# A second home in SBUF for seven of an expert's twelve weight units, with copies by ScalarE and VectorE, in a float32 mixture-of-experts layer

**Profile.** The page is one execution under the profiler, slowest core; times in us unless marked ns, Lnnn a source line. Parts: engine busy times, 40 slices in busy tenths (PEclk is TensorE's granted clock), DMA queues, the critical chain, the costliest instruction groups (busy, mean ns, idle before and its releaser), DMA issues.

```text
span 1759.0 us, 19137 instructions
## 1 busy us (share of the span) xinstructions
PE 1487.0 (85%) x6866; PEld 583.3 (33%) x6867; DVE 498.4 (28%) x1042; ACT 214.2 (12%) x516; POOL 146.4 (8%) x167
## 2 busy tenths in 40 slices
PE   0899999967989789997789777799979899987970
PEld 0475545534323223332223222233323233322320
DVE  3555757565111112111112111122112112211216
ACT  1212324321000000000000000000000000000001
POOL 1000000040000000000000000000000000000003
PEclk9999998975999999999999999999999999999995
DMA  9415521512989988899989999983998880999106
GB/s 300 178 49 195 212 102 42 181 67 106 359 305 407 407 331 308 310 375 405 408 328 401 405 407 405 407 330 102 407 407 310 342 310 24 354 405 407 63 18 238
DMA packets 175319, 488.97 MB, mean 278 GB/s; under 512 B 46624, under 2 KB 49696, under 8 KB 175040
## 3 DMA queue, kind: packets, MB, share of 16 engines
q1 hardware_dynamic: 133568, 441.49, 65.0%
q0 software_dynamic: 32176, 34.29, 6.0%
q10 hardware_dynamic: 9552, 12.89, 2.2%
HBM read 471.67 MB, written 16.79 MB: 278 GB/s over the span
## 4 chain that ended last, share of the span: by engine, by line
PE 36%; SPq 35%; DMA 9%; DVE 5%; issue 3%; ACT 1%; POOLq 0%; POOL 0%; ACTq 0%; DVEq 0%
SPq L422 34%; PE bank L1398 16%; PE bank L1409 8%; DMA wring<-in_expert_w_down_dram 7%; PE bank L1311 3%; PE bank L1201 2%; DVE resid L1126 1%; DMA x_rows<-h_rows,ids 1%; PE bank L1230 1%; PE bank L1416 1%; PE bank L1287 1%; PE bank L1350 1%; PE bank L1254 1%; PE bank L1389 1%; PE bank L1459 1%
## 5 line engine op out<-in xcount | busy, mean ns | idle before, releaser
L1398 PE MATMUL bank<-wring,xT 128*64 128x512 f32 x3072 | 711.6, 600 | 101.2 <-DMA wring<-in_expert_w_gate_up_dram 101.0
L1398 PEld LDWEIGHTS bank<-wring,xT 128*64 128x64 f32 x3072 | 205.1, 137 | 546.2 <-issue 323.4
L1409 PE MATMUL bank<-wring,aT 128*64 128x512 f32 x1536 | 358.2, 599 | 32.2 <-DMA wring<-in_expert_w_down_dram 32.2
L1096 DVE TENSOR_SCALAR lin<-bank 128x256 f32<-128x256 f32 x96 | 40.8, 425 | 682.2 <-ACT sig L719 682.2
L1409 PEld LDWEIGHTS bank<-wring,aT 128*64 128x64 f32 x1536 | 102.4, 136 | 242.6 <-issue 185.1
L525 POOL DMA_DIRECT2D y_slots<-y_row x48 | 40.8, 851 | 1130.9 <-DVE y_row L1109 1069.1
L719 ACT ACTIVATE sig<-bank 128x256 f32<-128x256 f32 x96 | 36.9, 384 | 747.9 <-PE bank L1398 747.9
L1201 PE MATMUL bank<-hT,ring 128*128 128x512 f32 x208 | 95.1, 614 | 1.2 <-DVE hT L810 1.2
L724 ACT COPY aT<-bank 128x256 f32<-128x256 f32 x96 | 35.8, 372 | 417.5 <-PE bank L1416 417.5
L1109 DVE TENSOR_TENSOR y_row<-bank,gate_row 128x512 f32<-128x512 f32 x48 | 33.2, 692 | 176.1 <-PE bank L1409 176.1
L501 POOL DMA_INDIRECT x_rows<-h_rows,ids x49 | 53.6, 1094 | 95.6 <-DVE ids L998 50.8
(11 more groups left out here) (243 smaller groups left out, 944.3 us busy)
## 6 DMA issues: line engine op xcount, KB each, us to landing
wring<-in_expert_w_gate_up_dram SPq DMA_DIRECT2D x256, 1024.0 KB, 18.4
wring<-in_expert_w_down_dram SPq DMA_DIRECT2D x128, 1024.0 KB, 19.2
ring<-in_ada_w_dram SPq DMA_DIRECT2D x12, 2048.0 KB, 13.0
y_slots<-y_row POOLq DMA_DIRECT2D x48, 256.0 KB, 14.4
ring<-in_w_in_dram SPq DMA_DIRECT2D x2, 2048.0 KB, 8.2
ring<-in_w_out_dram SPq DMA_DIRECT2D x2, 2048.0 KB, 15.2
ring<-in_w_in_dram SPq DMA_DIRECT2D x3, 1024.0 KB, 8.7
x_in<-in_x_dram ACTq DMA_DIRECT2D x1, 2048.0 KB, 17.0
```

Of the source, the lines that this page charges most:

```text
L1096: v.tensor_scalar(lin[:, b], gu[:, :, 1], 1.0 - LIMIT, 1.0 + LIMIT, ALU.max, ALU.min).then_inc(lin_ready[b], 1)
L1398: mm = t.matmul(bank[b][PT * c:PT * c + PT, :], xT[:, k % 4, k // 4, :], wring[:, place_of(UPC * b + q), kk, c * CW:(c + 1) * CW], start=F ...
L1409: mm = t.matmul(bank[2][PT * hf:PT * hf + PT, :], aT[:, b, m, c, :], wring[:, place_of(2 * UPC + q), kk, hf * CW:(hf + 1) * CW], start=(k ...
```

**Old kernel.**

| what | before |
|---|---|
| device time, median of 3 runs | 1760.25 us (1759.38 to 1765.16) |
| the profiled execution's own time | 1760.62 us |
| its span in the trace | 1759.0 us |
| PE (TensorE matmul) busy | 1487.0 us, 85% |
| DVE (VectorE) busy | 498.4 us, 28% |
| ACT (ScalarE) busy | 214.2 us, 12% |
| POOL (GpSimd) busy | 146.4 us, 8% |
| granted TensorE clock, mean | 0.959 |
| DMA | 488.97 MB, mean 278 GB/s |
| gate-up matmuls (L1398), idle before them for a weight DMA | 711.6 us busy, 101.0 us idle |
| down matmuls (L1409), idle before them for a weight DMA | 358.2 us busy, 32.2 us idle |

**Reference program.**

```python
def moe_ffn(h, router_w, router_b, w_gu, b_gu, w_dn, b_dn):     # 512 tokens, 32 experts, top 4
    logits = xt @ router_w + router_b
    top_val, top_idx = lax.top_k(logits, TOP_K)
    gates = jax.nn.softmax(top_val, axis=-1)
    ...                                                          # tokens sorted by expert
    def expert_block(args):
        xb = xt[tok]
        gu = xb @ w_gu[e] + b_gu[e]                              # w_gu[e]: 1024 x 2048, float32
        x_glu = jnp.minimum(gu[:, 0::2], SWIGLU_LIMIT)
        x_lin = jnp.clip(gu[:, 1::2], -SWIGLU_LIMIT, SWIGLU_LIMIT)
        act = x_glu * jax.nn.sigmoid(SWIGLU_ALPHA * x_glu) * (x_lin + 1)
        y = act @ w_dn[e] + b_dn[e]                              # w_dn[e]: 1024 x 1024, float32
        return y * g[:, None]

def reference(...):
    ...
    x = x + gate1 * hybrid_mixer(modulate(rmsnorm(x, norm1_gain), shift1, scale1), ...)
    x = x + gate2 * moe_ffn(modulate(rmsnorm(x, norm2_gain), shift2, scale2), ...)
    return rmsnorm(x, final_gain)
```

**Modification.** Units 0 to 6 each get a second place in SBUF, a stage, beside their fixed one, the home. From expert 1 on SyncE loads these seven into the stages, each after the previous content of the stage has been copied, and then units 7 to 11 into their homes as before. In every pass ScalarE copies units 0, 1, 2 and 4 and VectorE units 3, 5 and 6, after TensorE has used the unit in this pass and after the unit of the next pass's expert has landed; each copy moves 128 x 2048 float32 elements to the home. A table `fresh_i` says whether the next pass has a new expert: if so the source is the stage, if not it is the home itself. TensorE waits for the copy of units 0 to 6 instead of their load. The first expert's units are loaded to the homes. `x_rows`, `xT` and the load of the final gain are moved to make room.

```diff
--- before.py
+++ after.py
@@ -70,7 +70,6 @@
             return nc.alloc_sbuf_tensor_at(name, shape, dt, offset=base + offset)
 
         ring = at("ring", [P, SLOTS, NK, CW], F32, 0)
-        wring = at("wring", [P, UNITS, KQ, D], F32, 0)
         cursor = [96 * KB]
 
         def small(name, shape, dt):
@@ -200,11 +199,13 @@
         gated = at("gated", [P, 2, CW // 2], F32, R0 + 6 * KB)
         act_out = at("act_out", [P, 2, CW // 2], F32, R0 + 8 * KB)
         y_row = at("y_row", [P, CW], F32, R0 + 10 * KB)
+        halls = at("halls", [P, (R0 + 102 * KB) // 4], F32, 0)
         gain_f = at("gain_f", [P, D], F32, R3)
         junk_f = at("junk_f", [P, D], F32, R3 + 4 * KB)
         gate2_row = at("gate2_row", [P, CW], F32, R0 + 84 * KB)
-        x_rows = at("x_rows", [P, CW], F32, R0 + 88 * KB)
-        xT = at("xT", [P, 4, 2, PT], F32, R0 + 92 * KB)
+        x_rows = at("x_rows", [P, CW], F32, R0 + 86 * KB)
+        xT = at("xT", [P, 4, 2, PT], F32, R0 + 88 * KB)
+        fresh_i = at("fresh_i", [P, NP_TAB], I32, R0 + 102 * KB)
         pick = at("pick", [P, NT, P], BF16, R0 + 104 * KB)
         ids = at("ids", [P, 8], I32, R0 + 106 * KB)
         pick_e = at("pick_e", [P, PT], BF16, R0 + 106 * KB + 32)
@@ -249,6 +250,7 @@
         bias_step = sem("bias_step")
 
         unit_loaded = [sem(f"unit_loaded{i}") for i in range(UNITS)]
+        unit_copied = [sem(f"unit_copied{i}") for i in range(7)]
         unit_used = [sem(f"unit_used{i}") for i in range(UNITS)]
         pick_step, pick_ready, pick_e_ready = sem("pick_step"), sem("pick_ready"), sem("pick_e_ready")
         ids_done, ids_ready, x_rows_got, xt_done, xt_ready = (sem(n) for n in (
@@ -349,6 +351,19 @@
         EXPERT_SLOTS = [slot_at(G0), slot_at(G0 + 1), slot_at(G0 + 2), SLOTS - 1, slot_at(G0 + 3), slot_at(G0 + 4)]
         EXPERT_FREE = [STREAM[G0 - RING0 + i][1:] for i in range(3)] + [None] + [STREAM[G0 - RING0 + i][1:] for i in (3, 4)]
 
+        STAGES = [R0 + i * KB for i in (12, 20, 32, 40, 48, 56, 94)]
+        STAGED = len(STAGES)
+        UNIT = KQ * D
+
+        def stage_of(u):
+
+            return halls[:, STAGES[u] // 4:STAGES[u] // 4 + UNIT].rearrange("p (k n) -> p k n", k=KQ)
+
+        def home_of(u):
+
+            home = place_of(u) * UNIT
+            return halls[:, home:home + UNIT].rearrange("p (k n) -> p k n", k=KQ)
+
         def place_of(u):
 
             return 2 * EXPERT_SLOTS[u // 2] + u % 2
@@ -360,6 +375,14 @@
         def ada_chunks_over(j):
 
             return STEPS_TO[j] // NK if j >= 0 else 0
+
+        def copy_unit(engine, copy, u, fresh, loaded, p1):
+
+            home = place_of(u) * UNIT
+            src = engine.snap(fresh * (STAGES[u] // 4 - home) + home)
+            engine.wait_ge(unit_used[u], p1)
+            engine.wait_ge(unit_loaded[u], loaded)
+            copy(halls[:, home:home + UNIT], halls[:, bass.ds(src, UNIT)]).then_inc(unit_copied[u], 1)
 
         def expert_unit(e, u):
 
@@ -412,14 +435,29 @@
                         sp.wait_ge(pv_done, NU)
                     else:
                         sp.wait_ge(EXPERT_FREE[u // 2][0], EXPERT_FREE[u // 2][1])
-                sp.dma_start(wring[:, place_of(u)], expert_unit(0, u)).then_inc(unit_loaded[u], 16)
+                sp.dma_start(home_of(u), expert_unit(0, u)).then_inc(unit_loaded[u], 16)
             sp.wait_ge(tables_ready, 1)
-            with sp.Fori(1, NE) as e:
-
+            sp.wait_ge(resid_ready, 2 * NT)
+            sp.wait_ge(bgu_ready, 1)
+            sp.wait_ge(h2_stored, 16 * NT)
+            for u in range(STAGED):
+                sp.wait_ge(unit_copied[u], 1)
+                sp.dma_start(stage_of(u), expert_unit(1, u)).then_inc(unit_loaded[u], 16)
+            passes_before = sp.value_load(pend_i[0:1, 0:1], min_val=1, max_val=MAX_PASSES)
+            for u in range(STAGED, UNITS):
+                sp.wait_ge(unit_used[u], passes_before)
+                sp.dma_start(home_of(u), expert_unit(1, u)).then_inc(unit_loaded[u], 16)
+            with sp.Fori(2, NE) as e:
+
+                passes_to = sp.value_load(pend_i[0:1, bass.ds(e - 2, 1)], min_val=1, max_val=MAX_PASSES)
+                copies_to = sp.snap(passes_to + 1)
                 passes_before = sp.value_load(pend_i[0:1, bass.ds(e - 1, 1)], min_val=1, max_val=MAX_PASSES)
-                for u in range(UNITS):
+                for u in range(STAGED):
+                    sp.wait_ge(unit_copied[u], copies_to)
+                    sp.dma_start(stage_of(u), expert_unit(e, u)).then_inc(unit_loaded[u], 16)
+                for u in range(STAGED, UNITS):
                     sp.wait_ge(unit_used[u], passes_before)
-                    sp.dma_start(wring[:, place_of(u)], expert_unit(e, u)).then_inc(unit_loaded[u], 16)
+                    sp.dma_start(home_of(u), expert_unit(e, u)).then_inc(unit_loaded[u], 16)
 
 
         @block.gpsimd
@@ -707,9 +745,6 @@
             a.activation(warm[:], ident[:, 0:8], ACT.Sigmoid)
 
 
-            sc.wait_ge(bdn_ready, 1)
-            sc.dma_start(gain_f[:], final_gain.rearrange("(a d) -> a d", a=1).broadcast_to([P, D])).then_inc(fin_got, 16)
-
             def tokens_in(value):
 
                 sc.wait_ge(xt_done, value)
@@ -728,15 +763,31 @@
             sc.wait_ge(tables_ready, 1)
             sc.wait_ge(resid_ready, 2 * NT)
             n_passes = sc.value_load(passes_i[0:1, 0:1], min_val=NE, max_val=MAX_PASSES)
+            for u in range(STAGED):
+                sc.wait_ge(unit_loaded[u], 16)
+                sc.sem_inc(unit_copied[u], 1)
             with sc.Fori(0, n_passes) as p:
                 p1, p2 = sc.snap(p + 1), sc.snap(p + 2)
-                for b in range(2):
-                    sc.wait_ge(unit_used[UPC * b + UPC - 1], p1)
-                    sigmoids(b, p1)
-                    act_in(b, p1)
+                e_next = sc.value_load(etab_i[0:1, bass.ds(p1, 1)], min_val=0, max_val=NE - 1)
+                fresh = sc.value_load(fresh_i[0:1, bass.ds(p1, 1)], min_val=0, max_val=1)
+                loaded = sc.snap(e_next * 16 + 16)
+                copy_unit(sc, a.copy, 0, fresh, loaded, p1)
+                copy_unit(sc, a.copy, 1, fresh, loaded, p1)
+                sc.wait_ge(unit_used[UPC - 1], p1)
+                sigmoids(0, p1)
+                copy_unit(sc, a.copy, 2, fresh, loaded, p1)
+                act_in(0, p1)
+                copy_unit(sc, a.copy, 4, fresh, loaded, p1)
+                sc.wait_ge(unit_used[2 * UPC - 1], p1)
+                sigmoids(1, p1)
+                act_in(1, p1)
                 tokens_in(p2)
 
             stored = sc.snap(n_passes * 16 + 32)
+            copies = sc.snap(n_passes + 1)
+            for u in range(STAGED):
+                sc.wait_ge(unit_copied[u], copies)
+            sc.dma_start(gain_f[:], final_gain.rearrange("(a d) -> a d", a=1).broadcast_to([P, D])).then_inc(fin_got, 16)
             sc.wait_ge(unit_used[UNITS - 1], n_passes)
             sc.wait_ge(y_stored, stored)
             sc.sem_inc(experts_over, 1)
@@ -1055,6 +1106,7 @@
             ve.wait_ge(tab_done, 1)
             link(v.tensor_scalar(etab[:], bank[6][:, 0:NP_TAB], float(NE - 1), None, ALU.min))
             link(v.tensor_copy(etab_i[:], etab[:]))
+            link(v.tensor_tensor(fresh_i[:, 1:NP_TAB], etab[:, 1:NP_TAB], etab[:, 0:NP_TAB - 1], ALU.is_gt))
             link(v.scalar_tensor_tensor(ybase[:], iota_p[:], float(PT), bank[6][:, NP_TAB:2 * NP_TAB], ALU.mult, ALU.add))
             link(v.tensor_copy(ybase_i[:], ybase[:]))
             link(v.tensor_copy(pend_i[:], pend[:]))
@@ -1089,6 +1141,9 @@
             with ve.Fori(0, n_passes) as p:
                 p1, p2, p3 = ve.snap(p + 1), ve.snap(p + 2), ve.snap(p + 3)
                 next_pick(p2, p2)
+                e_next = ve.value_load(etab_i[0:1, bass.ds(p1, 1)], min_val=0, max_val=NE - 1)
+                fresh = ve.value_load(fresh_i[0:1, bass.ds(p1, 1)], min_val=0, max_val=1)
+                loaded = ve.snap(e_next * 16 + 16)
 
                 def gate_and_multiply(b):
                     gu = bank[b][:].rearrange("p (f two) -> p f two", two=2)
@@ -1100,6 +1155,8 @@
                     v.scalar_tensor_tensor(act_out[:, b], gu[:, :, 0], LIMIT, gated[:, b], ALU.min, ALU.mult).then_inc(act_ready[b], 1)
 
                 gate_and_multiply(0)
+                for u in (3, 5, 6):
+                    copy_unit(ve, v.tensor_copy, u, fresh, loaded, p1)
                 gate_and_multiply(1)
                 v.tensor_scalar(pick_e[:], expert_of_row[:], etab[:, bass.ds(p1, 1)], None, ALU.is_equal).then_inc(pick_e_ready, 1)
                 token_ids(p3)
@@ -1389,14 +1446,18 @@
                     mm = t.transpose(bank[6][:, m * P:(m + 1) * P], x_rows[:, m * P:(m + 1) * P], ident[:])
                 mm.then_inc(xt_done, 1)
 
-            def gate_up(b, q, loaded):
-
-                pe.wait_ge(unit_loaded[UPC * b + q], loaded)
+            def gate_up(b, q, loaded, p1):
+
+                u = UPC * b + q
```

(10 more changed lines are left out.)

**Outcome.** The kernel now needs 8.0% more time.

| what | before | after |
|---|---|---|
| device time, median | 1762.7 us (4 runs, 1759.38 to 1770.2) | 1905.55 us (4 runs, 1904.5 to 1906.67) |
| ratio | | 1.0804, 95% interval 1.0766 to 1.0843 |
| span in the trace | 1759.0 us | 1902.9 us |
| PE busy | 1487.0 us, 85% | 1495.3 us, 79% |
| DVE busy | 498.4 us, 28% | 670.7 us, 35% |

What follows compares the result with a forecast made beforehand. One-pass experts were taken as bound by DMA, longer ones by TensorE. Terms of 610, 27, 210 and 452 us made a loop of 1299 us against 1267, so +32 us: 1792 us, range 1774 to 1814.

Steps and rivals of the forecast that it cites:

- no bytes are removed and the copies block: Expert loop: same bytes loaded; ScalarE's bank 0 sigmoid waits behind copies 0 and 1, VectorE's second gating behind copy 6.
- the path through unit 6 sets the end of a one-pass pass: One-pass expert: its pass cannot end before the next expert's staged unit 6, issued after all five home units, has landed.
- every pass of a longer expert takes 22.6 us: Experts of several passes: bound by TensorE at 22.6 us a pass; 27 such passes, 610 us.
- The size of a one-pass pass: One-pass experts in the loop: six singles at 35 us, 210 us, and fourteen at 32.3 us, 452 us.
- The first pass, forecast at 27 us: Very first pass of the expert loop: a term of 27 us in the sum.
- the landing of the last staged unit: Single after an idle stretch: DMA restarts some 5 us ahead, so twelve units end at 26.5 us into the pass.
- The fourteen later one-pass passes: Later singles, after the first of a run: about 32.3 us each, 452 us in all.
- The copy itself: Copy of a staged unit at a single pass's end: about 2.2 us, within 8.5 us including gating, transposes and down units.
- The other way: Expert loop: staged loads arrive early, copies hide everywhere, ten idle stretches each give back up to 18 us; 1685 us; faster 0.08.

**Why the forecast had the right direction and the right links, and too small a size.**

**The main cause of the 143 us.** A ring of waits in every pass of a one-pass expert. SyncE issues the next expert's staged units (0 to 6) only behind the last home unit (11), which is free at the end of a pass; the staged units must land and be copied; the copies stand ahead of the sigmoid and the gating of the same pass; and only behind these comes the rest of the pass, with the last use of unit 11. It takes 38.1 us a time where such a pass took 22.6 or about 31.5, twenty times: +195 us. Against it stand 61 us that the second place did save, in the first passes of seven longer experts. The cause is shown from both sides: with only the staged units issued ahead of the home units the kernel took 1785 us, with only the copies moved behind the sigmoids and gatings 1754 us, against 1906 with neither and 1763 before the change. Copies of the same size that wait for no load cost nothing (1760 us).

**That no bytes are removed and the copies block: right.** The forecast named these links: ScalarE's sigmoid behind the copies of units 0 and 1, VectorE's second gating behind the copy of unit 6, and SyncE's order as what makes unit 6 late. The Trainium skill, page "PSUM — Partial Sum Buffer", section "Engine vs sequencer instructions", says that the queues of ScalarE, VectorE and GpSimd are strict FIFO. By that rule a sigmoid whose own input is ready still stands behind a copy that waits, and the trace agrees: in one such pass ScalarE's sigmoid ran at 1025.96 us, right behind the copy of unit 1, while its input had been complete since about 1012.7.

**That the path through unit 6 sets the end of a one-pass pass: right.** TensorE's longest stop, 12 us in front of the first transpose of the activations, looks like the cause and isn't all of it. With ScalarE's four copies moved to the end of the pass the stop went to the second transpose and the kernel took 1938 us; with VectorE's three moved it took 1874 us, so neither half alone is the cause.

**That every pass of a longer expert takes 22.6 us: right.** They took 22.6 to 23.0 us.

**The size of a one-pass pass: wrong, and this is the step that failed.** The forecast had 35 us for the first after a longer expert and 32.3 for the others, 662 us for twenty; they took 762.7. That is 101 of the 111 us by which the total was missed. The first pass, forecast at 27 us, took 32.9, and the loop began 2.6 us later. Of the 101 us the six first ones made 22 (232 instead of 210) and the fourteen others 78 (530 instead of 452).

For the first of a run, the landing of the last staged unit was set at 26.5 us into the pass: twelve units at 2.64 us each, from a restart of the loads 5 us ahead. In one such pass of the trace after it came 31.2 us into the pass (1005.68 to 1036.88), although the loads restarted earlier, 7.9 us ahead (997.79). From restart to last landing that is 39.1 us instead of 31.7. A load counts as landed when its semaphore has got 16 increments. The rate was about right: from the 14th semaphore increment of the first unit to that of the last, eleven units took 29.6 us, 2.7 each. (The 400 to 408 GB/s that the forecast read make 2.57 to 2.62 us, not 2.64; over twelve units that is under 1 us.) The rate is read where the queue never runs dry, and hides two delays that a pass pays once when it does: the first unit took 5.7 us from its issue to its 14th increment instead of 2.64, and the last two increments came 3.5 us behind the 14th, when the DMA share was down to 0.13. The Trainium skill, page "DMA: Bandwidth & Descriptors", section "Why a DMA increments its semaphore by 16 and not by 1", says that a DMA's semaphore counts engines that finish independently, and only the full 16 means that all data has landed; this trace agrees, with full rate until 1032 and the landing at 1036.88. Which engines lag, and why, no run shows.

The fourteen later one-pass passes were taken as bound by the rate of the loads, as before the change: there the forecast left its own mechanism. They are the same ring as the first of a run, and each took 37 to 40 us. With its own 35 us for them too the forecast would have been 38 us nearer.

**The copy itself: over-sized.** 2.2 us was scaled from copies of 512 elements out of PSUM; VectorE's copy in SBUF took 1.23 us. From the landing of unit 6, the last staged one, to the next output product it is 7.2 us, not 8.5. This hid a part of the error above.

**The other way, that all copies hide and the kernel takes 1685 us: not reached by this order of loads.** With the copies at the end of the pass the kernel took 1754 us, so of the lead that the buffer could give only 0.6% came out as time.

**What to carry to other kernels.**

Before adding a copy that waits for a load, look at what stands behind it in the same engine's program, and follow the wait round: if the load can only be issued once the work behind the copy is done, the pass is a ring, and its time is the sum of its latencies, whatever the bandwidth. In such a sum a transfer counts from issue to landing, not by the rate of a full queue. A ring with several parallel links needs all of them taken away, or one link that they share (moving four of seven copies made it slower, moving all seven or reordering the loads cut it), and the longest stop in the trace is not proof that its link alone is the cause.

**What the runs showed of the hardware that I had not expected.**

- VectorE copied 128 x 2048 float32 from SBUF to SBUF in 1.23 us, ScalarE in 1.90 us. Seven such copies a pass, waiting for no load, changed neither TensorE's busy time (711.7 against 711.6 us for the gate-up matmuls) nor the total (ratio 0.9989, 0.995 to 1.0029).
- Landing lags the mean activity of the DMA engines: full rate until 1032 us, 53 GB/s at a share of 0.13 from 1033 to 1034, landing at 1036.88. The last two of a load's 16 increments came 3.5 us behind the 14th, from the second staged unit of the pass on; in the kernel before it was 0.3 to 0.7 us in the same stretch.
- After a stop of 11.5 us the granted clock was 0.50, the lower level of 1.2 GHz, and sixteen matmuls took 5.38 us instead of 3.60. Where another wait followed, that cost nothing; with ScalarE's four copies moved to the end of the pass it lay on the ring, and in one such pass two down units took 5.68 us instead of 3.65.
